# One 1 MB weight load dealt out as 15 transfers of 15, 14, 13 ... 2 and 9 rows

## What was changed

The load of the pair at slab 100 is cut by rows into fifteen transfers, of 15, 14, 13 ... 3, 2 and 9 rows, each on a semaphore of its own. TensorE waits for all fifteen ahead of slab 100 and for nothing more ahead of slab 101. The rows, their bytes and their places in memory are the same, and all other loads are as they were.

```diff
+S_DEALT = 100
+DEALT = [sum(range(16 - n, 16)) for n in range(15)] + [P]
...
+        s_dealt = [sem(f"dealt_rows{n}_landed") for n in range(len(DEALT) - 1)]
...
+            def dealt_load(s):
+                sp.wait_ge(s_used, s - RING + GROUP)
+                for n, landed_rows in enumerate(s_dealt):
+                    rows = slice(DEALT[n], DEALT[n + 1])
+                    sp.dma_start(raw[rows, s % RING:s % RING + GROUP, :],
+                                 slabs[s // GROUP][rows].rearrange("p (a n) -> p a n", a=GROUP)).then_inc(landed_rows, 16)
...
             for s in range(4, SLABS - GROUP, GROUP):
-                group_load(s)
+                if s == S_DEALT:
+                    dealt_load(s)
+                else:
+                    group_load(s)
...
                 if s < GROUP:
                     pe.wait_ge(s_first[s], 16)
+                elif s == S_DEALT:
+                    for landed_rows in s_dealt:
+                        pe.wait_ge(landed_rows, 16)
+                elif s == S_DEALT + 1:
+                    pass
```

## The computation

```python
h = rms_norm(x, mix_norm)
aq, ak, av, rq, rk, rv, rg, gate_a, gate_r = split(h @ w_in)
attn_out = gqa_attention(rope(rms(aq)), rope(rms(ak)), av) @ w_attn_o
ret_out = (group_norm(bidirectional_retention(rq, rk, rv)) * silu(rg)) @ w_ret_o
x = x + (sigmoid(gate_a) * attn_out + sigmoid(gate_r) * ret_out) @ w_out
x = x + square(relu(rms_norm(x, mlp_norm) @ w_up)) @ w_down      # d_ff = 4096
x = x + sigmoid(rms_norm(x, ple_norm) @ w_ple_gate) * (p @ w_ple)
out = rms_norm(x, final_norm)
```

## Where the time went without the edit

| | |
|---|---|
| time, median of two runs | 224.6 us |
| the profiled execution: its time / span of its slowest core | 224.98 us / 223.4 us |
| spans of the cores | 220.2 to 223.4 us |
| PE (TensorE) busy | 195.8 us, 88% |
| DVE / ACT busy | 65.1 us, 29% / 37.3 us, 17% |
| read from memory | 69.64 MB, 313 GB/s over the span |
| pair loads | 62 of 1024 KB, median 26.5 us from issue to landing |

### One profiled run, no edit

One profiled execution on the slowest core, in us unless ns is written; L12 is line 12 of the kernel. 1 busy time (PEld: TensorE's weight loads), 2 busy tenths in 40 slices (PEclk: granted clock), 3 DMA queues, 4 the chain that ended last, 5 costly groups with the idle time before them and its releaser, 6 DMA issues.

```text
span 223.4 us, 3017 instructions; the slowest of 8 cores (220.2 to 223.4 us)
## 1 busy us (share of the span) xinstructions
PE 195.8 (88%) x1052; PEld 103.3 (46%) x1052; DVE 65.1 (29%) x207; ACT 37.3 (17%) x75; POOL 0.3 (0%) x5
## 2 busy tenths in 40 slices
PE   7399999999999999999998689999999776556980
PEld 7276972444546745959642233333333122111570
DVE  0320667888788340111051411000000000001453
ACT  0443009231018421000101000211020011000141
POOL 0000000000000000000000000000000000000000
PEclk9769999999999999999999999999999999999996
DMA  4999999999999999999999999999999999999701
GB/s 109 213 367 325 333 346 342 337 356 318 342 353 329 351 330 342 349 331 330 337 330 349 336 321 339 345 343 351 343 346 343 351 339 333 340 333 345 262 13 47
DMA packets 10818, 70.10 MB, mean 314 GB/s; under 512 B 1202, under 2 KB 1586, under 8 KB 2868
## 3 DMA queue, kind: packets, MB, share of 16 engines
q1 hardware_dynamic: 10512, 69.70, 92.4%
q10 hardware_dynamic: 292, 0.21, 0.4%
HBM read 69.64 MB, written 0.26 MB: 313 GB/s over the span
## 4 chain that ended last, share of the span: by engine, by line
PE 62%; DMA 19%; SPq 13%; DVE 2%; issue 2%; ACT 1%; DVEq 0%; ACTq 0%
PE bank L290 23%; DMA raw_slabs<-in_slabs 19%; SPq L243 13%; PE bank L357 12%; PE bank L319 7%; PE bank L456 7%; PE bank L295 3%; PE bank L579 2%; PE bank L424 2%; PE bank L478 2%; PE bank L366 2%; PE bank L400 1%; PE bank L443 1%; PE bank L333 0%; DVE x_gained L1018 0%
## 5 line engine op out<-in xcount | busy, mean ns | idle before, releaser
L290 PE MATMUL bank<-raw_slabs,x_gained 128*64 128x512 f32 x256 | 57.6, 596 | 2.5 <-DMA raw_slabs<-in_slabs 1.9
L290 PE MATMUL bank<-raw_slabs,x_all 128*64 128x512 f32 x128 | 30.0, 598 | 8.6 <-DMA raw_slabs<-in_slabs 8.6
L290 PEld LDWEIGHTS bank<-raw_slabs,x_gained 128*64 128x64 f32 x256 | 18.3, 137 | 35.1 <-issue 34.7
L357 PE MATMUL bank<-x_gained,raw_slabs 128*128 128x512 f32 x64 | 28.3, 595 | 0.0
L290 PEld LDWEIGHTS bank<-raw_slabs,x_all 128*64 128x64 f32 x128 | 9.0, 136 | 27.2 <-issue 27.2
L1049 DVE SCALAR_TENSOR_TENSOR x_gained<-bank,small,x_own 128x256 f32<-128x256 f32 x2 | 0.9, 480 | 67.0 <-PE bank L290 67.0
L357 PEld LDWEIGHTS bank<-x_gained,raw_slabs 128*128 128x128 f32 x64 | 11.8, 190 | 15.0 <-issue 15.0
L319 PE MATMUL bank<-raw_slabs,x_gained 128*128 128x256 f32 x64 | 16.5, 416 | 1.9 <-DMA raw_slabs<-in_slabs 1.4
L456 PEld LDWEIGHTS bank<-work_b,x_all 128*128 128x128 f32 x128 | 14.4, 192 | 1.6 <-issue 1.6
L319 PEld LDWEIGHTS bank<-raw_slabs,x_gained 128*128 128x128 f32 x64 | 12.9, 208 | 4.8 <-issue 3.0
L456 PE MATMUL bank<-work_b,x_all 128*128 128x128 f32 x128 | 14.8, 277 | 0.0
(11 more groups left out here) (153 smaller groups left out, 144.9 us busy)
## 6 DMA issues: line engine op xcount, KB each, us to landing
raw_slabs<-in_slabs SPq DMA_DIRECT2D x62, 1024.0 KB, 26.5
x_all<-in_x_all SPq DMA_DIRECT2D x4, 512.0 KB, 10.8
raw_slabs<-in_slabs SPq DMA_DIRECT2D x3, 512.0 KB, 11.1
raw_slabs<-in_slabs SPq DMA_DIRECT2D x2, 256.0 KB, 28.0
parameters_b<-in_par_b SPq DMA_DIRECT2D x1, 346.0 KB, 14.0
out_x<-x_own SPq DMA_DIRECT2D x1, 128.0 KB, 1.9
out_x<-x_own ACTq DMA_DIRECT2D x1, 128.0 KB, 2.1
parameters_a<-in_par_a ACTq DMA_DIRECT2D x1, 72.0 KB, 6.5
```

The costliest lines, as they stand in the source:

```text
L290: m = pe.matmul(ps[bank][hh * TOK:(hh + 1) * TOK, :], lhs, raw[:, s % RING, hh * C:(hh + 1) * C], start=first, stop=last)
L357: m = pe.matmul(ps[2 + h % 2][:, :], raw[:, s % RING, k * P:(k + 1) * P], xg[:, k, :], start=k == 0, stop=k == KD - 1)
```

## Expected

The weight stream was taken to bound the kernel from about 176 us, until the slowest DMA engine empties its queue. Of a 2.3 us excess, 0.7 us or all would show, completions perhaps a few tenths: +1.1, 225.7 us, range 223.8 to 227.9.

## Timing with the edit

Run time went up by 1.8%.

The changed kernel takes 228.28 us, the median of 11 runs, against 224.5 us of 10 runs of the kernel before; the ratio is 1.0181, with a 95% interval of 1.0148 to 1.0213, so about 4 us more. The ratio leaves slow executions out, as the one of 241.63 us among the ten before, so it isn't quite that of the two medians. The prediction was 225.7 us with a range of 223.8 to 227.9. The profiled execution took 228.84 us, its slowest core (core 4) spans 227.3 us.

A forecast was written before the change was run, and what follows sets the result against it.

The forecast's parts named there:

- The weight stream bounds the kernel from about 176 us: In 190 to 200 us TensorE is busy 5.81 of 10 us, the 16 DMA engines 99% at 335 GB/s.
- the load that lands at 212.36 us: End of the chain of waits: issued at 179.72 us, landing 32.64 us later, with 11 us of fixed work behind it.
- A transfer of n rows uses n engines: At the dealt pair, engines 0 and 1 get 15 rows of 8 KB, the next 14, the last none.
- Fourteen more issues of SyncE cost nothing: At the dealt pair, 4.6 us of added SyncE issues stay hidden, as loads take a median 26.0 us to land.
- The few tenths for fourteen completions on engine 0: Fourteen more completions on engine 0 may add a few tenths of a us.
- The same bytes at the same 0.39 us a row: In the dealt pair, each 8 KB row takes 0.39 us at 20.9 GB/s an engine; seven extra rows are 2.7 us.
- an excess of 2.3 us on the first engines: Seven extra rows, 2.7 us, shrink to about 2.3 as other engines run dry; 0.7 us or all of it shows.
- Uneven shares at the end of the stream: The dealt pair's unequal rows per engine are never evened out, so the slowest engine empties its queue later: +1.1 us taken.
- this lead: Lead of the mean DMA engine over the last, from 208 us to 212.36: 1.6 us from the missing shares.
- The strongest other side: Late engines are high-numbered, relieved by up to eight rows; stream ends about 1 us sooner, 223.6 us; no separate chance given.

## Review

### Why the prediction was wrong

**The main cause.** The 1 MB pair was cut by rows, so that its transfers wrote a part of the 128 partitions each. While they were under way, the rows of all pairs, on all 16 DMA engines, took nearly twice as long: the engines moved 197 GB/s at a busy share of 1.0 where they had moved about 340, a row of 8 KB took 0.67 us in place of 0.39. This went on for 10 to 12 us, up to four times the 3.1 us that the pair needs at 340 GB/s, and only a part came back in a stretch at 416 GB/s. Over 160 to 200 us the mean rate of the eight cores fell from 337.3 to 313.4 GB/s, 2.8 us of the stream, and on the slowest core from 342 to 304, 4.4 us. On that core TensorE waited 5.2 us for the pair (0.4 before), it used the last pair of w_down 4.1 us later than before, and the kernel took about 4 us more (228.28 against 224.5 us).

What shows it: the pair cut into only two transfers with even shares, by rows, had six to eight microseconds at about 200 GB/s with the engines full; the same two halves of memory written to all 128 partitions of one slab each had none (327.1 against 342.9 GB/s over the 40 us). Written by rows, but read by columns, it was slow again (330.6), and 8 KB rows of other pairs took a median of 547 to 613 ns beside it; cut by columns at both ends it moved 336.1, and such rows took their 309 ns. Eight transfers of 16 rows with even shares took 1.1% more time (interval 0.4 to 1.9) where the change took 1.8% (1.5 to 2.1).

What is shown is that the partitions a transfer writes decide. On core 3 the halves by rows moved 180 to 217 GB/s, after 328 before and 422 behind it. How the partitions do it is not shown: no packet in the traces names its engine or its partition.

**Point by point.**

- *The weight stream bounds the kernel from about 176 us, so its very end counts: the load that lands at 212.36 us.* The first half is right, TensorE waited for each of the last six pairs of w_down. The second isn't quite: that last load held TensorE up for 0.27 us before and not at all with the change. The last pair of w_down, used at 207.88 in place of 203.77 us, set the end, and the 19.4 us behind it were as long as before.
- *A transfer of n rows uses n engines, so the first two get 15 rows and the last none.* Right in number: 112 more small packets, as that gives if each engine ends its part of a transfer with one. That small transfers fall to the same engines again shows in the kernel with 112 rows and eight transfers of two: on core 6 two chains took the single rows. In one chain a transfer's packets come ahead of the next one's, as the prediction assumed: with columns at both ends, eight rows of 4 KB, eight more, then the 8 KB rows of the next pair. The numbers of the engines aren't in the trace.
- *Fourteen more issues of SyncE cost nothing, as the queues stay full.* Held: the DMA share stayed at 0.98 to 1.04 through the pair's stretch. More completions weren't free in general, though: 14 transfers of 1 KB behind a whole pair took the share down to 0.42 and the kernel to 1.3% more time. The few tenths for fourteen completions on engine 0 no run shows by themselves. The 4-byte packets took 9 ns each before and a mean of 18 ns from 166 to 180 us of the changed kernel, so fourteen of them take 0.25 us.
- *The same bytes at the same 0.39 us a row, only dealt otherwise: an excess of 2.3 us on the first engines, of which 1.1 us show.* This is the step that failed: the price of a row. It was taken from transfers that write all 128 partitions, and used for a cut in which none does. The row cost 0.67 us, on all engines, and for other pairs beside the one that was cut too.
- *Uneven shares at the end of the stream.* A part at most. With 128 rows dealt evenly in eight transfers the rate fell to 322.5 GB/s, with the uneven deal to 313.4. How much of this last third is shares, how much more transfers, was not told apart: the kernel that was to do it (112 rows, then eight transfers of two) had the slow stretch itself. Nor does the end of the stream tell. Worked out from the packets of the last 10 us, the mean engine was done 2.8 us ahead of the last one before and 3.4 with the change, but the eight cores before differ from 1.5 to 4.6. The prediction took 1.6 us for this lead on core 4, up to 212.36 us; up to the last packet of the weights, at 214.6 us, it was 3.6.
- *The strongest other side: the late engines are relieved, and the kernel is faster.* Nothing of it was seen.

TensorE's granted clock fell to 0.50 of full speed from 179.6 to 186.4 us, within and behind the wait of 5.2 us. It cost nothing at the end: from 191.9 us on TensorE waited for loads again.

### What to carry to other kernels

If a load has to be cut, cut it by columns and keep all 128 partitions in each transfer: with the pair in two column halves the cores still moved 336.1 GB/s over the 40 us, with two row halves 327.1. Cut by rows in fifteen transfers, the pair took all DMA engines of core 4 from 342 to 197 GB/s, and not for its own bytes alone. In a profile look at GB/s beside the DMA share: here a share of 1.0 at 197 GB/s came with rows that took 0.67 us in place of 0.39, and a share of 0.42 at 147 GB/s with engines that had no work. And before a price from the trace is used for a new shape, ask what of the old shape it rested on.

### What the runs showed of the hardware

- The slow stretch holds more than the pair. One megabyte cut by rows gave 10 to 12 us at about 200 GB/s, some 2 to 2.4 MB, so other loads were slow too. With two halves it was six to eight. The fifteen transfers were under way through most of it: on core 4 the trace has 134 packets of 4 bytes, the ends of transfers, from 166 to 176 us, against 56 in the kernel before, and the cut adds 112 in all. What makes the stretch outlast the pair was not shown.
- After it the rate stood at 385 to 416 GB/s on all eight cores at once (180 to 185 us of the changed kernel) against 340 in the steady stream. The steady 340 is thus not the most that memory can give the eight cores. The packets say what differs: in the steady stream 64 to 68% of the 8 KB rows take less than 320 ns and the others up to 1.7 us, a mean of 381 to 392; from 180 to 184 us of the changed kernel the median is 312 to 314 ns, 80 to 87% take less than 320 and hardly any takes long. Why the long ones are missing there is open.
- With the clock at 0.88 the pair in two halves by rows lost rate but not time (ratio 0.9997, 0.994 to 1.005). On one chip, 16 minutes apart, the same kernel was limited by loads and then by TensorE.
